# Weight copies behind the sampled tile, dot products around the last residual, and spread weights in chunks of eight key blocks

### What is the reference?

```python
a = rmsnorm(h, norm_mix);  proj = a @ w_in            # q, k, v | delta q, k, v | z | a, b
h = h + concat(attention, delta_rule) @ w_out
c = rmsnorm(h, norm_ffn);  q = c @ peer_wq            # 8 heads x 2 halves of 128
v1, i1 = top_k(q[..., :128] . keys1, 16);  v2, i2 = top_k(q[..., 128:] . keys2, 16)
sc, ci = top_k(v1[:, None] + v2[None, :], 16)         # per token and head
expert = i1[ci // 16] * 128 + i2[ci % 16]             # one of 16,384
act = gelu(c . u_tab[expert])                         # 128 dot products of 1,024 per token
h = h + sum(softmax(sc) * act * v_tab[expert])
h = h + (p @ ple_in) * sigmoid(rmsnorm(h, norm_ple) @ ple_gate);  y = rmsnorm(h, norm_final)
```

### What was edited?

It has four parts.

```diff
-GROUP, PIECE, EB = 3, 32, 4
+GROUP, PIECE, EB = 3, 32, 8
...
-            TOP_AT[(_i - 5) * 16 + (3 if _i > 5 else 0) + 3 * _b + _x] = (_i, _b, _x)
+            TOP_AT[(_i - 5) * 16 + (3 if _i > 5 else 4) + 3 * _b + _x] = (_i, _b, _x)
...
+        if e == ALLT - 1:
+            points.update(r=8.0, e=8.0)
...
-            f = 1.0 if name == "l" else done / total
+            f = min(1.0, done / total + 1e-9)
...
+        sco2 = sums[:, 2:4, :].rearrange("p h (r t) -> p (h r) t", t=P)
+        cab = x1[:, :, :].rearrange("p r k -> p (r k)").rearrange("p (f k) -> p f k", f=2)
+        cabf = v1[:, :, :].rearrange("p r k -> p (r k)")
...
+                pool.wait_ge(s["ws_used"], W_USED["kv", 0, 0])
...
+                feed(ALLT - 1, "r")
                 for n in range(2):
                     residual(ALLT - 1, P, n)
+                feed(ALLT - 1, "e")
...
-            wc = sb("w_chunks", [P, 3, GROUP * P, EB])
+            wc = sb("w_chunks", [P, 2, GROUP * P, EB])
...
-                    if n >= 3:
-                        sp.wait_ge(s["vb_used"], EB * (n - 2))
+                    if n >= 2:
+                        sp.wait_ge(s["vb_used"], EB * (n - 1))
...
-                            for n in range(3):
+                            for n in range(2):
                                 chunk(grp * CHUNKS + n)
...
-                            if n % EB == EB - 1 and (n // EB + 2) % CHUNKS > 2:
-                                chunk(n // EB + 2)
+                            if n % EB == EB - 1 and (n // EB + 1) % CHUNKS > 1:
+                                chunk(n // EB + 1)
...
-                            m = t_.matmul(bank[2 * i + b][:, :], wc[:, k % 3, i * P:(i + 1) * P, r],
+                            m = t_.matmul(bank[2 * i + b][:, :], wc[:, k % 2, i * P:(i + 1) * P, r],
```

More of the change, by code:

```diff
@@ L291, in layer @@
         sco = sb("key_scores", [P, 4, 4, P])
-        sco2 = sb("key_scores_left", [P, 4, P])
         sums = sb("sums", [P, 4, TOPK * TOPK])
@@ L303, in layer @@
         ci = sb("best_idx", [P, 2, TOPK], U32)
-        cab = sb("best_ab", [P, 2, 2 * TOPK], U32)
-        cabf = sb("best_abf", [P, 4 * TOPK])
         gs = sb("gate_sum", [P, 2, 5 * PH])
@@ L452, in dve_best_experts @@
             dve.drain()
-            v.tensor_copy(cabf[:, :], cab[:, :, :].rearrange("p f k -> p (f k)"))
+            v.tensor_copy(cabf, cab[:, :, :].rearrange("p f k -> p (f k)"))
             dve.drain()
-            v.tensor_tensor(eq, cabf[:, :].rearrange("p (k o) -> p k o", o=1).to_broadcast([P, 4 * TOPK, TOPK]),
+            v.tensor_tensor(eq, cabf.rearrange("p (k o) -> p k o", o=1).to_broadcast([P, 4 * TOPK, TOPK]),
                             iota16.rearrange("p (o a) -> p o a", o=1).to_broadcast([P, 4 * TOPK, TOPK]), ALU.is_equal)
@@ L1822, in expert_half @@
             h_of = [h0] + [hs[:, (i - 1) % GROUP, :] for i in DENSE] + [h7, h8]
-            after_choice = (sco2[:, :, :].rearrange("p r t -> p (r t)"), sco[:, 0, :, :].rearrange("p r t -> p (r t)"))
+            after_choice = (sums[:, 0:2, :].rearrange("p h k -> p (h k)"), sco[:, 0, :, :].rearrange("p r t -> p (r t)"))
             def gst_of(n):
@@ L1858, in expert_half @@
             vb_in = [sem(f"v_block_in{k}") for k in range(4)]
-            wc_in = [sem(f"w_chunk_in{k}") for k in range(3)]
+            wc_in = [sem(f"w_chunk_in{k}") for k in range(2)]
             block = ctx.enter_context(nc.Block())
@@ L1904, in chunk @@
                         all_spilled(GROUP * (n // CHUNKS + 1))
-                    if n >= 3:
-                        sp.wait_ge(s["vb_used"], EB * (n - 2))
+                    if n >= 2:
+                        sp.wait_ge(s["vb_used"], EB * (n - 1))
                     grp, k = divmod(n, CHUNKS)
-                    sp.dma_start(wc[:, n % 3, :, :].rearrange("p (n t) r -> p n (t r)", t=PIECE),
+                    sp.dma_start(wc[:, n % 2, :, :].rearrange("p (n t) r -> p n (t r)", t=PIECE),
                                  spill[grp * GROUP * NPIECE:(grp + 1) * GROUP * NPIECE, :, k * EB * PIECE:(k + 1) * EB * PIECE]
-                                 .rearrange("n p t -> p n t")).then_inc(wc_in[n % 3], 16)
+                                 .rearrange("n p t -> p n t")).then_inc(wc_in[n % 2], 16)
                 def block_in(n):
@@ L2020, in v_block @@
                     if r == 0:
-                        pe.wait_ge(wc_in[k % 3], 16 * (k // 3 + 1))
+                        pe.wait_ge(wc_in[k % 2], 16 * (k // 2 + 1))
                     pe.wait_ge(vb_in[n % 4], 16 * (n // 4 + 1))
```

### What does the profiler show before the change?

One profiled execution on the slowest core, in us unless ns is written; L12 is line 12 of the kernel. 1 busy time (PEld: TensorE's weight loads), 2 busy tenths in 40 slices (PEclk: granted clock), 3 DMA queues, 4 the chain that ended last, 5 costly groups with the idle time before them and its releaser, 6 DMA issues.

```text
span 4282.8 us, 46000 instructions
## 1 busy us (share of the span) xinstructions
PE 3398.1 (79%) x16154; PEld 2690.2 (63%) x16154; DVE 2910.9 (68%) x6533; ACT 1149.1 (27%) x2662; POOL 1794.5 (42%) x1503
## 2 busy tenths in 40 slices
PE   2557998878886767674677899999996998978798
PEld 1446987777776766563565676776774565545554
DVE  0233266878888768874997698697786776677752
ACT  0213242424233223221992132232430110000013
POOL 4000003333344644463225555555554665665630
PEclk8668999989898879786667999999998999989899
DMA  9414337676777887796778999999999999999970
GB/s 294 109 30 177 144 142 278 253 280 251 275 265 265 330 305 284 255 325 256 270 255 320 354 402 389 367 393 377 350 367 357 384 386 397 397 388 394 392 277 19
DMA packets 434400, 1258.27 MB, mean 294 GB/s; under 512 B 62039, under 2 KB 179319, under 8 KB 406506
## 3 DMA queue, kind: packets, MB, share of 16 engines
q0 software_dynamic: 209232, 762.41, 47.8%
q1 hardware_dynamic: 210554, 421.53, 27.4%
q10 hardware_dynamic: 14384, 71.40, 4.2%
HBM read 1194.11 MB, written 86.15 MB: 299 GB/s over the span
## 4 chain that ended last, share of the span: by engine, by line
DMA 20%; PE 15%; DVE 7%; POOL 4%; ACT 3%; issue 2%; ACTq 1%; SPq 0%; DVEq 0%; POOLq 0%
PE pbank L2025 9%; DMA expert_rows<-in_peer_u_dram,slot_data 9%; DMA expert_rows<-in_peer_v_dram,slot_data 8%; POOL expert_rows L339 4%; DMA v_blocks<-in_peer_v_dram 3%; DVE expert_rows L401 2%; PE pbank L2010 2%; ACT late_sb L2141 2%; PE pbank L2054 2%; PE pbank L1993 2%; DVE late_sb L2291 1%; ACT late_sb L2143 1%; ACTq L2142 1%; DVE late_sb L2303 1%; SPq L1916 0%
## 5 line engine op out<-in xcount | busy, mean ns | idle before, releaser
L339 POOL DMA_INDIRECT expert_rows<-in_peer_u_dram,slot_data x1088 | 1377.7, 1266 | 2085.2 <-DVE slot_data L401 1222.6
L401 DVE CUSTOM_DVE_ANT_0 expert_rows<-expert_rows,c_three 128x1024 f32<-128x1024 f32 x1088 | 1297.5, 1223 | 416.3 <-DMA expert_rows<-in_peer_u_dram,slot_data 403.1
L2025 PE MATMUL pbank<-v_blocks,w_chunks 128*128 128x512 f32 x3072 | 1402.1, 615 | 149.3 <-DMA v_blocks<-in_peer_v_dram 94.9
L2025 PEld LDWEIGHTS pbank<-v_blocks,w_chunks 128*128 128x128 f32 x3072 | 943.0, 311 | 555.4 <-issue 195.1
L2291 DVE SCALAR_TENSOR_TENSOR late_sb<-expert_rows,slot_data,late_sb 128x1024 f32<-128x1024 f32 x320 | 411.7, 1287 | 159.1 <-DMA expert_rows<-in_peer_v_dram,slot_data 151.9
L339 POOL DMA_INDIRECT expert_rows<-in_peer_v_dram,slot_data x320 | 364.6, 1139 | 217.9 <-DVE late_sb L2291 161.6
L2010 PE MATMUL pbank<-late_sb 128*128 128x128 f32 x1536 | 271.4, 337 | 88.6 <-ACT late_sb L2143 59.1
L2010 PEld LDWEIGHTS pbank<-late_sb 128*128 128x128 f32 x1536 | 248.8, 243 | 134.9 <-issue 122.3
L2303 DVE TENSOR_SCALAR late_sb<-iota,slot_rows 128x128 f32<-128x128 f32 x768 | 218.1, 371 | 72.3 <-ACT slot_rows L2132 55.7
L2141 ACT ACTIVATE late_sb<-iota,slot_rows 128x128 f32<-128x128 f32 x768 | 243.3, 390 | 9.5 <-ACT weight_stage L2150 4.5
L963 PE MATMUL mbank<-cT_sb,w_ring 128*128 128x128 f32 x1536 | 183.2, 282 | 12.5 <-DMA w_ring<-relaid_weights 12.5
(11 more groups left out here) (406 smaller groups left out, 4213.0 us busy)
## 6 DMA issues: line engine op xcount, KB each, us to landing
w_ring<-relaid_weights SPq DMA_DIRECT2D x168, 1024.0 KB, 8.0
v_blocks<-in_peer_v_dram SPq DMA_DIRECT2D x256, 512.0 KB, 11.4
w_chunks<-spread_weights SPq DMA_DIRECT2D x64, 768.0 KB, 22.7
spread_weights<-weight_stage ACTq DMA_DIRECT2D x12, 2048.0 KB, 10.5
spread_weights<-late_sb ACTq DMA_DIRECT2D x12, 2048.0 KB, 10.4
late_sb<-relaid_weights ACTq DMA_DIRECT2D x20, 1024.0 KB, 8.7
expert_rows<-in_peer_u_dram,slot_data POOLq DMA_INDIRECT x1088, 8.5
w_ring<-in_w_in_dram SPq DMA_DIRECT2D x9, 1024.0 KB, 12.1
```

The lines of the kernel that those rows point to most:

```text
L339: nc.gpsimd.indirect_dma_start(rows[:, n % RING, :], None, u_tab if kind == "u" else v_tab, bass.IndirectOffsetOnAxis(ap=idx[:, at:at + 1] ...
L401: nc.vector.tensor_tensor_reduce(out=rows[:, n % RING, :], in0=rows[:, n % RING, :], in1=c[:, i % 3, :], scale=1.0, scalar=0.0, op0=ALU.mu ...
L2025: m = t_.matmul(bank[2 * i + b][:, :], wc[:, k % 3, i * P:(i + 1) * P, r], vb[:, n % 4, b * 512:(b + 1) * 512], start=(e == 0), stop=(e == ...
```

### How fast was the old version?

| | us |
|---|---|
| median of 3 runs (lowest to highest) | 4287.77 (4286.82 to 4290.85) |
| the profiled execution | 4284.86 |
| its span, first to last instruction | 4282.8 |
| mean granted clock of TensorE | 0.876 |
| busy: PE, PE's loads, DVE, ACT, POOL | 3398.1, 2690.2, 2910.9, 1149.1, 1794.5 |
| DMA | 1258.27 MB, 294 GB/s on average |

### Did it help?

Change in run time: -1.7%.

The changed kernel takes 4214.41 us (median of 4 runs, 4211.35 to 4222.6) beside 4289.31 for the kernel before (4 runs, 4286.82 to 4296.81): a ratio of 0.9825, with a 95% interval of 0.9806 to 0.9845, or 75 us (66 to 83). The forecast was 4200 and a gain of 88; the time lies within the range of 4163 to 4245. Of the four terms, the copies' was too small, that of tile 8's rows was right, the chunks' was too large, and the choice's had the wrong sign.

The account below looks back on a forecast made before the run. Bounds: PE waiting behind early copies in the head, VectorE in the last mixer tile, then full DMA engines, with PE until 2715 us. Gains 46 + 21 + 3 + 18 = 88 us gave 4200 us, range 4163 to 4245.

Parts of the forecast that it names:

- The copies: Head: POOL's copies wait for the sampled tile's kv piece, so PE's three waits of 47.9 us shrink; 46 us gained (39 to 50).
- The slack: Head: delayed copies end by 175 us, SP wants them at 280; 105 us of slack.
- The rows of tile 8: Last mixer tile: sixteen dot products move around the residual, easing PE's and ScalarE's waits for VectorE; 21 us gained (8 to 30).
- the 4 us set aside for them: End of tile 8: eight rows behind the residual reach 1 to 7 us past SP's last stores; 4 us lost.
- The choice of tile 5: Expert half, steps 0 to 8: four pieces move to steps where VectorE waits for gathers; 3 us gained (8 gained to 3 lost).
- The chunks: Expert half: eight-block chunks use 1 KB packets instead of 512 bytes; 18 us gained (19 lost to 35 gained).
- The packets' price: Chunk transfers: a 1 KB packet costs 47.5 ns, so a pair of 512-byte packets saves 8.9 ns.
- from 2400 to 3237 PE is the bound, and what counts is its waits: Group 1: waits for v blocks go from 24.9 us to 22; 3 us gained (19 lost to 12 gained).
- Rival (b): Chunks give nothing or take some: ten of 16 chunks stop PE in group 1, 19 us lost there; 4222 us; chance 0.15.
- Rival (a): Weight loads of v blocks slow at 32 bytes of stride, 537 ns each; 113 us slower, about 4400; chance 0.05.
- (c): Tile 8's rows give nothing, since VectorE's row stream there waits for gathers; 4221 us; chance 0.10.
- (d): The head's gain is given back by late copies or by output weights beside them holding the tile; 4246 us; chance 0.06.

Follow-up runs that it names:

- the earlier normalisation: Normalisation of c_three one step earlier; on the changed kernel with tile 5's choice at step 0: 4168.69 us; chunks also in three transfers: 4170.73; chunks of four blocks: 4178.29.
- the parts: Each eight-block chunk fetched in three transfers behind blocks 3, 5 and 7, on the changed kernel with tile 5's choice at step 0: 4197.7 us.

### Why was the prediction right, point by point?

The gain came within 13 us of the forecast partly by luck: the copies gave 12 us more than forecast and the rows 3 more, the choice 9 less and the chunks 19 less. Two mechanisms of four held.

**The copies: right, too small.** Forecast 46 with a high end of 50, measured 58 alone, whose interval allows 46, and 59.5 in the trace, which doesn't. The 47.9 us of waits went as they should. Of the rest, 11.6 us, 0.8 is that the first products start earlier (42.12 us instead of 42.88), and 10.9 is PE itself: windows up to the end of the kv product, before and after

```profile
42.00:139.20 97.20, 48.43 (x209) 35.16 (x210) 0.00 (x0) 2.60 (x8) 17.28 (x23) 0.67 0.90 294
```

```profile
42.00:79.70 37.70, 37.58 (x209) 26.61 (x210) 0.00 (x0) 1.84 (x4) 0.00 (x0) 1.00 0.76 200
```

have 48.43 us of PE's work before and 37.58 after, in as many instructions. The granted clock rose from 0.67 to 1.00: 32 query products took 7.09 us behind an idle 24.63 us, and 64 of them take 7.36 now, 222 ns each against 115, the lower of the two levels (1.2 GHz) against the upper (2.4). The step that failed was to take PE's own durations for fixed while taking its stops away. The slack was as said: copies done by about 173 us, 175 forecast.

**The rows of tile 8: right.** 21 forecast, 24 measured (17 to 32). The eight rows ahead of the residual lie in its wait, and the e rows reach past the second residual by about the 9 us that the half's end takes: of the 4 us set aside for them 1.3 is seen (13.2 against 11.9 us to the first instruction of the expert half).

**The choice of tile 5: wrong sign.** 3 gained was forecast, with 3 lost as the end; 6 lost was measured, 12 in steps 10 to 16. Two steps failed. VectorE was as busy as ScalarE in steps 0 to 8, so I let the stage shrink with VectorE's work. With the choice shifted alone VectorE is busy 185.5 us in these steps instead of 203.1, and they take 223.0 us instead of 224.6; ScalarE's 199.6 us became 199.3, so it is ScalarE that holds them, as far as the two traces show. And I named VectorE's waits for gathers as the cover of the four pieces; it covered 6.5 of 18.1 us.

**The chunks: wrong.** 18 gained was forecast, 0 measured (8 lost to 6 gained). The packets' price was right: from 3450 to 3950 us of the trace after,

```profile
DMA packets 64517, 198.24 MB, mean 396 GB/s; under 512 B 5735, under 2 KB 19623, under 8 KB 64504
...
w_chunks<-spread_weights SPq DMA_DIRECT2D x9, 1536.0 KB, 24.7
```

8,000 us of engine time less 44,958 packets of 4 KB at 163 ns leave 48.6 ns for each of 13,824 packets of 1 KB, as an estimate; 47.5 was the forecast. The trace's records of single packets agree: on average a packet of 1 KB took 47.4 ns here, and one of 512 bytes 28.6 ns from 3500 to 4050 us before. The Trainium skill ("DMA: Bandwidth & Descriptors", section "Specifications") has line rate from 512 bytes on; by these rows a packet of 1 KB moves 1.16 times what 512 bytes do in the same time, so the measurement decides against it. A chunk landed after 24.7 us, not after the 27.1 of the forecast. Group 2's row stream got some 6 us shorter with the chunks alone (steps 62 to 112, 740.0 to 733.5; 738.1 in the changed kernel), and 9 with the earlier normalisation, of 12 forecast for a somewhat longer stage. What failed is the step "from 2400 to 3237 PE is the bound, and what counts is its waits". PE's share of 95% was no bound: it stopped for c_three whenever it came early, so its waits changed their name, 24.9 + 23.0 us before and 52.8 after. Steps 16 to 60 got longer, with the DMA engines under their share; how much of that is these stops and how much the longer burst stays open. Rival (b) had the outcome right, at 15%, and the mechanism wrong: not one of 16 chunks stopped PE in group 1. Its time, 4222, and the forecast's 4200 lie on either side of the 4214 measured.

**Rival (a)** fell: 315 ns a load, far from the 437 that the products hide. **Rivals (c) and (d)** fell as above.

### What carries over to other kernels?

An engine that is 95% busy isn't the bound if it also waits for a step that another engine sets: take its largest wait away, and see whether the sum of its waits falls or only their names change. Copies that nobody needs soon belong behind the loads that somebody waits for, and what is won there can be more than the wait: here 59.5 us for 47.9 of waits, with TensorE's granted clock at 1.00 instead of 0.67. Where two engines wait for each other in turn, as here for c_three and for the slots, moving the first step ahead was worth more than any change of transfer sizes: 25 to 36 us by the ratios, and the fastest two kernels of this study are among those (4169 and 4171 us).

### What was not expected of the hardware?

Taking 47.9 us of stops out of TensorE's head made its remaining work there 10.9 us shorter, as the granted clock rose from 0.67 to 1.00. And the two queues move packets in equal numbers with packets of 1 KB as with 512 bytes; from 3722 to 3728 us of the trace after, amid a chunk (packets, MB, share of 16 engines):

```profile
q0 software_dynamic: 498, 1.84, 78.4%
q1 hardware_dynamic: 500, 0.51, 24.7%
```

With as many packets of twice the size a chunk of 1.5 MB lands in 23.6 us, where one of 768 KB took 22.7 before (medians of the pages). How much of group 1's 19 us with large chunks is the engines' waits, and how much the longer burst, was not separated: the parts took 16 of them off with PE's stops as long as before, and the earlier normalisation all of them, each in one trace.
